# Leaving out the permutation of the expert turns in a two-layer mixture-of-experts trunk

### What does this kernel compute?

```python
def hier_moe(h, wg, bg, wr, br, w_gate, w_up, w_down):
    ht = h.reshape(t, d)                                   # t = 256, d = 1024
    glog = (ht @ wg + bg).astype(jnp.float32)
    g_sel = jnp.argmax(glog, axis=-1)                      # one group of experts
    ...
    top_v, top_i = lax.top_k(elog, TOP_K)                  # two experts in it
    gate_w = jax.nn.softmax(top_v, axis=-1) * p_g[:, None]
    eid = (g_sel[:, None] * EXPERTS_PER_GROUP + top_i).reshape(-1)
    ...
    def run_block(args):
        idx, e = args
        xb = ht_pad[idx]
        hid = jax.nn.silu(xb @ w_gate[e]) * (xb @ w_up[e])
        return hid @ w_down[e]                             # 1024x512, 1024x512, 512x1024 f32
```

### What does the change do?

The numbers `multi4`, `single4` and `both4` and the function `shift` go. The table is spread with the identity (`ident`) in place of the matrix `moved`, and that product stands ahead of the sum that counts the turns. In `experts` the turn of each token is compared with the plain turn number. The first turn is as before, then come the turns of several-block experts in a row, then those of one-block experts alone.

```diff
@@ route
-                multi4, single4, both4 = (slotsum[:, i:i + 1] for i in range(4, 7))
+                v.tensor_tensor(expand[0:NB, :, :], byblk[0:NB, :].rearrange("p (c b) -> p c b", b=1).to_broadcast([NB, COLS, NB]),
+                                ident[0:NB, 0:NB].rearrange("p (c b) -> p c b", c=1).to_broadcast([NB, COLS, NB]),
+                                ALU.mult).then_inc(m.tables, 1)
                 link(v.tensor_tensor(holes, every, two, ALU.subtract))
...
                 link(v.tensor_reduce(holes, slotof[:, 0, :], AX.X, ALU.add))
-                link(v.tensor_scalar(slotof[:, 0, :], quad4[:, :], two, float(NSUB), ALU.is_lt, ALU.mult))
-                link(v.tensor_reduce(multi4, slotof[:, 0, :], AX.X, ALU.add))
-                link(v.tensor_scalar(single4, holes, float(NSUB), -float(NSUB), ALU.mult, ALU.add))
-                link(v.tensor_tensor(single4, single4, multi4, ALU.subtract))
-                link(v.tensor_scalar(both4, multi4, 2.0, float(NSUB), ALU.mult, ALU.add))
-                def shift(q4, up, down, n):
-                    link(v.tensor_scalar(up, q4, multi4[0:n, :], None, ALU.is_le))
-                    link(v.scalar_tensor_tensor(out=up, in0=q4, scalar=single4[0:n, :], in1=up, op0=ALU.min, op1=ALU.mult))
-                    link(v.tensor_scalar(down, q4, both4[0:n, :], 0.0, ALU.subtract, ALU.min))
-                    link(v.scalar_tensor_tensor(out=down, in0=q4, scalar=multi4[0:n, :], in1=down, op0=ALU.is_gt, op1=ALU.mult))
-                    link(v.tensor_tensor(up, up, down, ALU.add))
-                up, down = slotsum[0:NB, 0:1], slotsum[0:NB, 7:8]
-                shift(turn0, up, down, NB)
-                link(v.tensor_tensor(up, up, b, ALU.add))
-                link(v.tensor_scalar(moved[0:NB, :], iota[0:NB, 0:NB], up, None, ALU.is_equal))
-                v.tensor_tensor(expand[0:NB, :, :], byblk[0:NB, :]..., moved[0:NB, :]..., ALU.mult).then_inc(m.tables, 1)
@@ experts
-                up, down = r1[:, 10:12, :], r1[:, 12:14, :]
-                link(v.tensor_scalar(gturn[:, :, :], gturn[:, :, :], float(NSUB), None, ALU.mult))
-                shift(gturn[:, :, :], up, down, P)
-                link(v.tensor_tensor(gturn[:, :, :], gturn[:, :, :], up, ALU.add))
-                link(v.tensor_tensor(hot, wide(gturn[:, :, :], MAXP), by_turn(quad4[:, :]), ALU.is_equal))
+                link(v.tensor_tensor(hot, wide(gturn[:, :, :], MAXP), by_turn(iota[:, 0:MAXP]), ALU.is_equal))
```

More of the change, by code:

```diff
@@ L169, in trunk @@
         classes = V[:, 896:896 + 4 * NE].rearrange("p (c e) -> p c e", c=4)
-        moved = V[:, 896:896 + NB]
         hitb = V[:, 732:732 + 5 * NE].rearrange("p (c e) -> p c e", c=5)
@@ L1132, in route @@
                 link(v.tensor_reduce(holes, slotof[:, 0, :], AX.X, ALU.add))
-                link(v.tensor_scalar(slotof[:, 0, :], quad4[:, :], two, float(NSUB), ALU.is_lt, ALU.mult))
-                link(v.tensor_reduce(multi4, slotof[:, 0, :], AX.X, ALU.add))
-                link(v.tensor_scalar(single4, holes, float(NSUB), -float(NSUB), ALU.mult, ALU.add))
-                link(v.tensor_tensor(single4, single4, multi4, ALU.subtract))
-                link(v.tensor_scalar(both4, multi4, 2.0, float(NSUB), ALU.mult, ALU.add))
-                def shift(q4, up, down, n):
-                    link(v.tensor_scalar(up, q4, multi4[0:n, :], None, ALU.is_le))
-                    link(v.scalar_tensor_tensor(out=up, in0=q4, scalar=single4[0:n, :], in1=up, op0=ALU.min, op1=ALU.mult))
-                    link(v.tensor_scalar(down, q4, both4[0:n, :], 0.0, ALU.subtract, ALU.min))
-                    link(v.scalar_tensor_tensor(out=down, in0=q4, scalar=multi4[0:n, :], in1=down, op0=ALU.is_gt, op1=ALU.mult))
-                    link(v.tensor_tensor(up, up, down, ALU.add))
-                up, down = slotsum[0:NB, 0:1], slotsum[0:NB, 7:8]
-                shift(turn0, up, down, NB)
-                link(v.tensor_tensor(up, up, b, ALU.add))
-                link(v.tensor_scalar(moved[0:NB, :], iota[0:NB, 0:NB], up, None, ALU.is_equal))
-                v.tensor_tensor(expand[0:NB, :, :], byblk[0:NB, :].rearrange("p (c b) -> p c b", b=1).to_broadcast([NB, COLS, NB]),
-                                moved[0:NB, :].rearrange("p (c b) -> p c b", c=1).to_broadcast([NB, COLS, NB]),
-                                ALU.mult).then_inc(m.tables, 1)
                 link(v.tensor_copy(tab[0:1, 0:1], slotsum[0:1, 1:2]))
@@ L1159, in route, with experts @@
                 picks(route_ins, pick[0], iota[:, :], gpos, m.pick)
-                return shift
-            def experts(l, route_ins, part, shift):
+            def experts(l, route_ins, part):
                 m = moe[l]
@@ L1281, in _ @@
             route_link = Link(dve, moe[0].link)
-            experts(0, route_link, 7, route(0, route_link))
+            route(0, route_link)
+            experts(0, route_link, 7)
             dve.memset(vlru[:, :, 0:LTAPS - 1], 0.0).then_inc(pad_ready, 1)
@@ L1337, in _ @@
             route_link = Link(dve, moe[1].link)
-            experts(1, route_link, None, route(1, route_link))
+            route(1, route_link)
+            experts(1, route_link, None)
             dve.wait_ge(root_ready, 5)
```

### What does the profiler show before the change?

The page is one execution under the profiler, slowest core; times in us unless marked ns, Lnnn a source line. Parts: engine busy times, 40 slices in busy tenths (PEclk is TensorE's granted clock), DMA queues, the critical chain, the costliest instruction groups (busy, mean ns, idle before and its releaser), DMA issues.

```text
span 1352.1 us, 17657 instructions
## 1 busy us (share of the span) xinstructions
PE 987.8 (73%) x6064; PEld 546.0 (40%) x6064; DVE 632.4 (47%) x1031; ACT 385.6 (29%) x449; POOL 128.3 (9%) x172
## 2 busy tenths in 40 slices
PE   6992997856667767677788988777666767656767
PEld 4772776433222222223236876545222212212315
DVE  2599746522533433444432697551344234334334
ACT  2352331222322322332323252303123222222322
POOL 5185200000000000000000650002000000000000
PEclk8995997878887787898889998879788788889979
DMA  9949348599899799999999977609889999999992
GB/s 357 317 161 417 133 184 346 227 396 405 331 421 422 289 419 422 420 368 407 422 418 398 409 310 316 271 31 422 341 328 423 422 421 422 422 421 422 422 421 89
DMA packets 87813, 473.04 MB, mean 350 GB/s; under 512 B 10936, under 2 KB 21720, under 8 KB 40920
## 3 DMA queue, kind: packets, MB, share of 16 engines
q1 hardware_dynamic: 87176, 472.23, 86.2%
q10 hardware_dynamic: 592, 0.23, 0.1%
HBM read 603.50 MB, written 1.05 MB: 447 GB/s over the span
## 4 chain that ended last, share of the span: by engine, by line
DMA 36%; PE 34%; DVE 18%; SPq 5%; issue 3%; ACT 3%; DVEq 1%; POOL 0%; ACTq 0%
DMA wbuf<-in_moe_w_down 17%; DMA wbuf<-in_moe_w_up 15%; PE ps L1582 11%; PE ps L1617 7%; DVE trio L930 5%; DVE wbuf L1236 3%; DVE wbuf L1239 3%; PE ps L1436 2%; DMA adabuf<-in_ada_w 2%; SPq L413 2%; PE ps L1443 2%; PE ps L1553 2%; PE ps L1559 2%; SPq L460 2%; DVE side L859 1%
## 5 line engine op out<-in xcount | busy, mean ns | idle before, releaser
L1582 PE MATMUL ps<-wbuf,rowsum 128*32 128x512 f32 x2368 | 351.4, 754 | 230.2 <-DVE wbuf L1239 222.1
L709 ACT ACTIVATE wbuf<-wbuf 128x2048 f32 x102 | 194.7, 1912 | 450.9 <-DMA wbuf<-in_moe_w_up 224.8
L1582 PEld LDWEIGHTS ps<-wbuf,rowsum 128*32 128x32 f32 x2368 | 96.7, 152 | 482.3 <-issue 232.9
L1236 DVE COPY wbuf<-wbuf 128x2048 f32 x102 | 125.0, 1226 | 327.7 <-DMA wbuf<-in_moe_w_up 183.8
L1617 PE MATMUL ps<-wbuf,V 128*32 128x512 f32 x1184 | 148.2, 648 | 40.0 <-DVE wbuf L1239 36.4
L1239 DVE COPY wbuf<-wbuf 128x2048 f32 x102 | 125.2, 1227 | 15.0 <-DVE wbuf L1236 9.7
L1617 PEld LDWEIGHTS ps<-wbuf,V 128*32 128x32 f32 x1184 | 38.0, 117 | 139.0 <-issue 86.1
L930 DVE SCALAR_TENSOR_TENSOR trio<-V,par,trio 128x256 f32<-128x256 f32 x150 | 86.7, 634 | 1.1
L1559 PE MATMUL ps<-sg,V 128*128 128x256 f32 x304 | 73.4, 385 | 2.7 <-DVE V L1267 2.7
L1559 PEld LDWEIGHTS ps<-sg,V 128*128 128x128 f32 x304 | 55.2, 191 | 24.4 <-issue 13.9
L547 POOL TENSOR_TENSOR sg<-trio 128x512 f32<-128x512 f32 x4 | 5.1, 1276 | 594.1 <-ACT trio L755 593.9
(11 more groups left out here) (327 smaller groups left out, 1059.0 us busy)
## 6 DMA issues: line engine op xcount, KB each, us to landing
wbuf<-in_moe_w_gate SPq DMA_DIRECT2D x168, 1024.0 KB
wbuf<-in_moe_w_up SPq DMA_DIRECT2D x152, 1024.0 KB
wbuf<-in_moe_w_down SPq DMA_DIRECT2D x148, 1024.0 KB
adabuf<-in_ada_w SPq DMA_DIRECT2D x18, 2048.0 KB, 13.3
side<-in_moe_w_up SPq DMA_DIRECT2D x16, 1024.0 KB
wbuf<-in_ada_w SPq DMA_DIRECT2D x3, 4096.0 KB, 19.1
wbuf<-in_cm_w SPq DMA_DIRECT2D x8, 1024.0 KB, 12.1
adabuf<-in_fin_ada_w SPq DMA_DIRECT2D x4, 2048.0 KB, 10.1
```

What stands on the lines that cost most here:

```text
L709: a.activation(piece(l, i, ph, PIECE), piece(l, i, ph, own), ACT.Copy).then_inc(m.lane1, 1)
L1236: v.tensor_copy(piece(l, i, ph, 2 * PIECE), piece(l, i, ph, own[0])).then_inc(m.lane23, 1)
L1582: last = mm(ps[SLOTS * j:SLOTS * (j + 1), bank, :], xg[:, SLOTS * j:SLOTS * (j + 1), 4 * h + k], piece(l, i, ph, j * PIECE)[:, k * F:(k + ...
```

### What were the times without the change?

| | before |
|---|---|
| median of three runs | 1361.67 us (1358.28 to 1361.9) |
| the profiled execution | 1353.8 us |
| its span | 1352.1 us |
| TensorE busy (matmuls) | 987.8 us, 73% |
| VectorE busy | 632.4 us, 47% |
| ScalarE busy | 385.6 us, 29% |
| moved by DMA | 473.04 MB, mean 350 GB/s |
| queue of the weights (q1) | 86.2% of 16 engines' span |
| mean granted TensorE clock | 0.858 |
| chain that ended last | DMA 36%, PE 34%, DVE 18%, SPq 5% |

### What did the forecast say?

The weights' stream was taken to bound the turns, with bytes unchanged and order mattering through idle queues. Order losses of 20 us less 7.6 us from earlier routing gave about +12 us: 1373 us, range 1359 to 1386.

### What happened to the run time?

New time over old: 1.0075, so slower.

| | before | after |
|---|---|---|
| median of five runs | 1359.04 us (1358.28 to 1361.9) | 1371.05 us (1367.1 to 1371.53) |
| ratio | | 1.0075, 95% interval 1.0056 to 1.0095 |
| span of the profiled execution | 1352.1 us | 1369.2 us |
| weights' queue, share of the span | 86.2% | 85.2% |
| VectorE instructions | 1031 | 993 |

The kernel became 12.0 us slower by the medians. The spans lie 17.1 us apart, because the profiled execution of before (1353.8 us) was quicker than its timed ones; what follows adds up to the spans. In 13 later executions, beside the experiments, the kernel before had a median of 1354.6 us (1350.28 to 1361.9). So 1353.8 us is a usual time for it, and the loss may be nearer 16 us than 12; the changed kernel was not timed again there.

A forecast was written before the change was run, and what follows sets the result against it.

The forecast's parts named there:

- The direction and the net: Whole kernel: slower, 20 us lost less 7.6 gained, about +12 us; chance of slower 0.75.
- The loss through the order: Turns of both layers: moving the 4-load turn from place 1 to the end costs 20 us in sum.
- Its part for place 1: Step from turn 0 to turn 1: a 2-load turn there loses about 10 us in the first layer, 8 in the second.
- A moved 4-load turn: End of each layer's turns: the 4-load turn moved there pays its full 60 us.
- Turn 1 with 2 loads: Place 1: the turn still takes its 36 us or so, perhaps 34, since TensorE bounds it.
- the 28 us that would have turned the sign: Place 1: 2-load turn at engine pace, about 28 us, saves 8 us a layer; kernel ends at 1358; chance of faster 0.12.
- The remainder: First layer: two 2-load turns in a row add perhaps 2 us of loss.
- the first three phases of turn 1 stream in during the gathering: Before turn 1: while TensorE gathers for 19 us, three phases load at 421 GB/s, 12 pieces with a 4-load turn.
- a 2-load turn is bounded by TensorE's own work: Turns with 2 loads a phase: 36.6 us at a DMA share of 0.85, set by TensorE, leaving queues idle.
- The routing chain: Ahead of turn 0: the earlier spreading product shortens the chain by 3.8 us in each layer, 7.6 us in all.
- the earlier product: Routing: the table's spreading product moves from 231.14 to 227.33 us, on the chain straight to turn 0, 3.8 us a layer.

### Why was the prediction right, and where it missed?

**The main cause.** The change takes the turn with four loads a phase away from place 1, behind the first turn. There TensorE uses no weights for 19 us while the tokens are gathered, and the weights' stream can only work ahead by three phases, the size of its ring. The issue of loads waited up to 23.8 us before and 25.1 after for a free place. With 4 loads a phase the three phases are 12 pieces of 1.05 MB, 30 us at 422 GB/s, which bridges that wait: the stream stayed at 420 GB/s. With 2 loads they are 6 pieces, 15 us, and it fell to 212 GB/s in the first layer (137 in the second), then to 231 and 271 in turn 1. The kernel moves the same 473 MB. The idle queue time in gathering and turn 1 rose from 3.8 to 27.0 us and from 7.0 to 25.7; part of it came back later, and the turns as a whole grew by 14.8 and 14.5 us. With the old routing work kept and the kernel before at 1354.6 us, the full new order took 1378.86 us. Putting just that one turn back to place 1, with all the rest in a row, took 1361.56; alternating, but starting with a 2-load turn, took 1373.22.

**The direction and the net were right, the net partly by luck.** The forecast was 1373 us, +12; the medians gave 1371.05, +12.0. It was a difference of two terms, and both came out larger than forecast. The 12.0 also rests on a median of 1359.04 us for the kernel before, which had 1354.6 in 13 other executions; the spans of the two traces differ by 17.1.

**The loss through the order: 20 us forecast, 29.3 measured** in the traces' turns (442.6 and 416.9 us in place of 427.8 and 402.4). This is the step that missed, in size. Its part for place 1 was forecast at 10 and 8 us; the run with that turn put back shows 10.7 and 10.7. The 8 came from a turn 1 of 51.5 us in the second layer, a window that began 2 us before the gathering there was over; from the right border it is 49.5, and 60 less 49.5 is 10.5. A moved 4-load turn did pay its 60 us (62.0, 58.8, 60.6). Turn 1 with 2 loads was assumed at 34 to 36 us and took 39.2 and 37.2. In the first layer that goes with the clock: TensorE was busy for 34.0 of the 39.2 us at a granted clock of 0.82, while in the kernel with the same order and the old routing it was busy for 30.1 of 34.7 us at 0.93. The stretch of turns was as long there (442.5 us), so this is not what made the loss larger. No such turn came near the 28 us that would have turned the sign. The remainder was forecast at 2 us and is 7.8 (4.0 and 3.8): the forecast saw the two 2-load turns meet (1.6 us more idle queue than apart) but missed two things. The partly filled last turn of one-block experts also loads only 2 pieces a phase, and it moved from place 7 to the end. And the program now ends on a phase at a low clock (6.20 us in place of 3.70, told below).

**Two reasons were not quite as told.** The forecast held that the first three phases of turn 1 stream in during the gathering. In its 19.0 us at 421 GB/s only 7.6 of the 12 pieces fit; turn 1's first loads were issued from about 261 us on, still in turn 0. It also held that a 2-load turn is bounded by TensorE's own work. In the one of 36.6 us TensorE was busy for 28.3 and waited 8.3 for the copies that VectorE makes of freshly landed weights.

**The routing chain: 7.6 us forecast, 8.5 measured.** From the copy of the ranks to turn 0 it took 28.25 and 27.76 us before, 23.56 and 23.95 after. With the order changed but the operations kept, it took 28.24 us, and that kernel's span was 10.8 us longer than that of the full change. Thus the chain leads to turn 0 without slack, as was said. The forecast had counted only the earlier product, 3.8 us a layer; the first layer gained 4.7, the second 3.8.

**A gain that was not in the sum: about 4 us between the layers.** That stretch shrank by 7.9 us, of which the routing explains 3.8. The first layer now ends with a light turn. The run with the old routing work and the same last turn had this stretch 2.3 us shorter than before, the one with one turn put back (same last turn again) 4.2 us shorter, and the one that ends on a 3-load turn 0.9 us longer. The chains agree: from the last matmul of the turns to the next weight load on the chain (`adabuf`) it took 25.4 us before, 22.7, 20.9 and 22.8 in the three kernels that end on the light turn, and 26.5 in the one that ends on a 3-load turn. So the next weights do start sooner behind a light last turn; why they do was not tested by itself.

By the sizes, then: 29.3 for the order, less 8.5 for the routing and about 4 between the layers, is about 17, against 20 less 7.6 in the forecast. The net of the medians agreed closer than its terms did.

### What carries over to other kernels?

- A ring of this kind works ahead by places, not by bytes. Where the compute engine makes a known pause in its use of the weights, compare the pause with the time that the ring's pieces take to load (here 25 us with 30 or with 15), and put the work with the most bytes a place right behind it. Here that one position was worth 21 of 29 us, the mixing of the rest the smaller part.
- To judge an order with unchanged bytes, look at the idle queue time stretch by stretch. Its total only repeats the length; its places show which position costs. The 2-load turns behind place 1, at 302 to 369 GB/s, gained or lost by their neighbours, while turns at about 422 GB/s keep their length wherever they stand, but for the first place and the last.
- Scheduling work on VectorE has a price that is paid before the first turn: here 3.8 to 4.7 us a layer for a permutation that saves 15. It is worth that. A rule that only fills place 1 keeps most of the gain; whether it can be had with fewer operations was not tried.

### What did the runs show of the hardware?

The end of the program depends on TensorE's clock in its last phase. Before, the last turn has 3 loads a phase. The windows show its last transfer, the two copies behind it, and the last 32 matmuls:

```profile
1311.60:1324.60 13.00, 12.19 (x72) 6.67 (x76) 4.41 (x5) 3.10 (x4) 0.00 (x0) 0.87 0.88 366
1324.60:1327.30 2.70, 2.18 (x25) 0.40 (x14) 2.46 (x2) 1.92 (x1) 0.00 (x0) 1.00 0.00 0
1327.30:1331.00 3.70, 3.63 (x32) 0.93 (x32) 1.67 (x4) 0.00 (x1) 0.00 (x0) 1.00 0.00 0
```

The kernel after ends on a turn with 4 loads; the same three windows:

```profile
1319.10:1339.30 20.20, 14.83 (x88) 7.04 (x88) 6.19 (x6) 4.91 (x4) 0.00 (x0) 0.83 0.93 387
1339.30:1341.90 2.60, 0.00 (x0) 0.00 (x0) 2.46 (x2) 1.91 (x1) 0.00 (x0) 0.67 0.00 0
1341.90:1348.10 6.20, 6.15 (x32) 1.31 (x32) 1.67 (x4) 0.00 (x0) 0.00 (x0) 0.59 0.00 0
```

With 3 loads TensorE was still at work, on the phase before, until the last one was ready, and ran it at the full 2.4 GHz (1.00) in 3.70 us. With 4 loads it had sat idle through the end of the 20.2 us transfer and the copies (PE busy 0.00 in the middle window). The granted clock had fallen to 0.59 over the last phase, mostly the lower level of 1.2 GHz, and the same 32 matmuls took 6.20 us. That is 2.5 us of the second layer's loss. The other kernels agree: the last phase took 6.51 us and 5.61 in the two that also end on a 4-load turn, and 3.69 in the one that ends on 3 loads. In the 4-load turns ahead of it the queues stay full at 422 GB/s, so that a slow phase there lies beside the next transfer; at the end there is none.
The Trainium skill, page "TensorE: Matmul & The Clock Gate", section "HAM oscillation — how this bites in real kernels", describes this pattern: a wait on DMA for the next slice of an operand throttles the array, so that the next tile starts cold. These windows agree with it, 3.70 against 6.20 us.

The queues never moved more than 422 to 423 GB/s in any window of a turn. The Trainium skill, page "DMA: Bandwidth & Descriptors", section "Where 436 GB/s comes from", puts the ceiling of the ports into SBUF at 435.2 GB/s; the 422 of the full turns lies 3% under it. The same section lets the HBM side bind such transfers at about 358 GB/s; here, with one core running, whole turns moved 422, and the measurement decides.
